# Residual rows of four tiles read back and turned by VectorE instead of transposed by TensorE

## The chip, the cores and the metric

The kernel runs on one core of one Trainium2 chip. The metric is device time in microseconds (us) of one execution; lower is better. Five engines work side by side, each through its own program in order: TensorE (PE, and PEld for its weight loads), VectorE (DVE), ScalarE (ACT), GpSimd (POOL), and SyncE (SP), which here only issues transfers (DMAs). They wait for one another through semaphores.

## The reference

One encoder layer in float32 over 1312 tokens (two sequences of 272 and 1040 rows, each with 16 meta tokens), model width 1024:

```python
x += W_out [ PoolMixer(u) | biMLSTM(q,k,v,o,gates) ],  (u,q,k,v,o,gates) = RMSNorm(x) @ W_in
x += ExpertChoiceSwiGLU(RMSNorm(x))

aff = jax.nn.softmax(jnp.matmul(t, w_router).astype(jnp.float32), axis=-1)
gate, idx = lax.top_k(aff.T, cap)
xe = t[idx]
hid = jax.nn.silu(jnp.einsum('ecd,edf->ecf', xe, w_gate)) * jnp.einsum('ecd,edf->ecf', xe, w_up)
ye = jnp.einsum('ecf,efd->ecd', hid, w_down) * gate[..., None].astype(hid.dtype)
```

Each of 16 experts chooses its `cap` best tokens of each sequence, so the router needs the logits of every token of a sequence before that sequence's choice is complete. A final RMSNorm follows.

## The kernel before

**Tiles and stages.** The tokens lie in 11 tiles of 128 rows (`NT` = 11; the last holds 32). Until about 612 us the kernel does the first norm, the input projection, the convolution, and the recurrent mixer in two passes of two heads. The *output projection* follows, from 612 to 780 us, one tile at a time in the order of `ORDER_B` (tiles 2 to 10, then 0 and 1; below, "tile n" is the n-th in this order, 0 to 10). Then the chosen tokens are gathered, and the experts run until about 1660 us.

**One tile of the output projection** is 16 matmuls of 128x512 on PE (`project`, two halves of eight). ScalarE copies each half out of its bank (`take_sum`), GpSimd adds the residual input rows (`add`, which counts `x2_ready`), weighs them by the norm's factor (`weigh`) and makes the reciprocal root; ScalarE scales the result (`scale`, `t_ready`). SP stores the residual rows (`acc_d`, "residual") and the normed rows (`t_d`, "ffn_in").

**The router** needs the residual rows with features on the partitions. PE transposes them (`transpose_x`, 8 transposes of 128x128), ScalarE copies these (`halves`), and PE multiplies by the router's weights (`partial_logits`, then `logits`). All of that is put between the projection matmuls of the next tile, in written order. After tile 6 (`STEP_A`) the affinities of the first tiles are complete, and VectorE begins to rank them (`rank`, rounds of MAX8, FIND_INDEX8, MATCH_REPLACE8).

**Mixer features.** For tiles 3 to 10 the mixer's rows are stored to `y_d` and `y1_d` and read back as quarter rows, so that VectorE can turn them in 32x32 blocks (`load_y` on SP, `turn_y` on VectorE, in the order of `TURNS`; "turn j" is the j-th of these). PE's `mixer_ready(n)` waits for the tile's turn and for its pooled features; before, also for the residual input rows (`x3_in`).

**SP's order in a tile.** In loop step n SP issues `load_y(n + 5)` (8 transfers), `load_pool(n + 2)`, `load_x3(n + 2)` (which waits until tile n is added), then in steps 0, 1, 2 a load of 2 MB of expert weights, then the two stores of tile n. SP waits in order: what stands behind a waiting transfer waits too.

**The start.** PE warms up on the identity (`warm`), multiplies the diagonal of the row factors (`token_factors`), and starts the first projection when VectorE has scaled the features (`h_ready`) and the first weights (`w_slot_in[0]`, 1600 KB) are in.

Of the kernel before, what the change touches and what calls it, by code (L numbers as in the profile page):

```python
# [21 lines left out]
P = 128  # L22
# [55 lines left out]

HALF_TILES = (NT - 1) // 2
# [20 lines left out]
def bank_plan():  # L100
# [24 lines left out]
    for n in range(NT):  # L125
        normed = [("tT", n - 1, 0), ("tT", n - 1, 1)] if n else []
        mixer = [("yT", n + 1)] if n + 1 < HELD else []
        parts, sums = ([("lp", n - 1)], [("lg", n - 1)]) if n else ([], [])
# [5 lines left out]
        elif n == SHORT:  # L134
            keys += mixer + normed + [("wo", n, 1)] + parts
        elif n == NT - 1:
            keys += normed + parts + [("wo", n, 1)] + sums + [("tT", n, 0)]
        else:
            keys += normed + parts + mixer + [("wo", n, 1)] + sums
# [35 lines left out]
def encoder_program(nc, x_prompt, x_sample, meta, g1, w_in, conv_w, conv_b, gate_b, pool_w, pool_scale,  # L175
# [12 lines left out]
    with ctx:  # L188
# [132 lines left out]
        ones_set = sem("ones_set")  # L321
        hh_ready, hh_sq = sem("hh_ready"), sem("hh_sq")
# [66 lines left out]
        y_apart = [arena[:, 31744 + n * 2 * PAIR:31744 + (n + 1) * 2 * PAIR] for n in range(NT - APART)]  # L389
        y1_t = [area("W", PAIR, shift=2 * Y_W + 2 * D + s * PAIR) for s in range(2)]  # L390
# [7 lines left out]
        g2c_in = sem("g2c_in")  # L398
# [26 lines left out]
        y1_out, y_turned = sem("y1_out"), sem("y_turned")  # L425
        x3_in = [sem("x3_in0"), sem("x3_in1")]
        g2_in, wr_in = sem("g2_in"), sem("wr_in")
# [29 lines left out]
        def load_y(sp, j):  # L457
# [3 lines left out]
            if j >= 2:  # L461
                sp.wait_ge(y_turned, j - 1)
            for src, to in ((y_d, y_t[j % 2][:, D_POOL:Y_W]), (y1_d, y1_t[j % 2]))[0:1 + (n >= HELD)]:
                quarters = src[rows, :].rearrange("(g t) (q f) -> q t g f", t=32, q=4)
                for q in range(4):
                    sp.dma_start(to[32 * q:32 * q + 32, :].rearrange("p (g f) -> p g f", g=4), quarters[q]).then_inc(y_in[j % 2], 16)

# [8 lines left out]
        def load_pool(sp, n):  # L476
# [3 lines left out]
            sp.dma_start(pooled(n).rearrange("p (j t) -> p j t", j=2), pool_d.rearrange("(j p) t -> p j t", p=P)[:, :, tile_cols(ORDER_B[n])]).then_inc(x3_in[n % 2], 16)  # L480
# [9 lines left out]
        def x3_count(n):  # L490

            return 16 * sum(1 + len(x_rows[ORDER_B[a]]) for a in range(n % 2, n + 1, 2))
# [49 lines left out]
        with nc.Block() as block:  # L542

            @block.sync
            def _(sp):
# [27 lines left out]
                def load_x(i):  # L573
                    if i == NT - 1:
                        sp.wait_ge(zeroed, 1)
                    for p0, src in x_rows[i]:
                        sp.dma_start(xin[i][p0:p0 + src.shape[0], :], src).then_inc(x_in[i], 16)
                    sp.dma_start(hT[:, :, tile_cols(i)], x_flipped.rearrange("p (k t) -> p k t", k=KT)[:, :, tile_cols(i)]).then_inc(tile_in[i], 16)
# [75 lines left out]
                sp.dma_start(g2b, g2[0:1, :].to_broadcast([P, D])).then_inc(g2_in, 16)  # L654
                sp.dma_start(wr, w_router[0].rearrange("(k p) e -> p k e", p=P)).then_inc(wr_in, 16)
                sp.dma_start(g2c[:, :], g2[0, :].rearrange("(k p) -> p k", p=P), allow_slow_non_contiguous=True).then_inc(g2c_in, 16)
# [10 lines left out]
                for n in range(HELD, NT):  # L667
                    i = ORDER_B[n]
                    sp.wait_ge(y_scaled_b, n + 1)
                    sp.dma_start(y1_d[i * P:(i + 1) * P, :], og[:, i, :, :].rearrange("p h d -> p (h d)")).then_inc(y1_out, 16)  # L670
                sp.wait_ge(y1_out, 16 * (NT - HELD))
# [7 lines left out]
                for n in range(NT):  # L679
# [8 lines left out]
                    if n in (0, 1, 2):  # L688
                        load_expert((1, 4, 5)[n])
                    if n == NT - BT - 1:  # L690
                        sp.wait_ge(y1_out, 16 * (NT - HELD))
# [5 lines left out]
                    sp.dma_start(t_d[i * P:(i + 1) * P, :], t_t[n % 2]).then_inc(t_out[n % 2], 16)  # L697
                for h in range(2):
# [27 lines left out]
            def _(pool):  # L726
# [201 lines left out]
                def weigh(n, h):  # L928
# [3 lines left out]
                    if n + h == 0:  # L932
                        pool.wait_ge(g2_in, 16)
# [102 lines left out]
            def _(act):  # L1036
# [382 lines left out]
                for n in range(NT - 1):  # L1419
# [13 lines left out]
                    if n:  # L1433
                        halves("tT", n - 1, tT_t)
                        if n != STEP_A:
# [1228 lines left out]
```

## Time and profile before

| | |
|---|---|
| median of 3 runs | 1680.69 us (1679.47 to 1681.07) |
| profiled execution | 1679.3 us, span of the trace 1677.5 us |
| TensorE busy | 1645.9 us, 98% of the span |
| VectorE, ScalarE, GpSimd busy | 520.5, 397.5, 506.5 us |
| mean granted TensorE clock | 0.996 |

The profiled execution is 1.4 us under the median; 1.8 us of it lie outside the span. A busy share says how long an engine had work, not that the end of the kernel hung on it: that is read from what ended the idle time before an instruction.

### The profile page before, as it was taken

What the parts mean: (1) busy time and instruction counts of PE and PEld (TensorE: products, weight loads), DVE (VectorE), ACT (ScalarE), POOL (GpSimd) and SP (SyncE); (2) the same over time, 40 slices, a digit from 0 to 9 for tenths busy, and PEclk for the clock granted to TensorE, in tenths of its full rate; (3) what the DMA queues carried; (4) which work ended last, traced back from release to release, by engine and by line L of the source; (5) the groups of instructions that cost most, each with busy time, mean ns of one, the idle gap of its engine ahead of it and who ended that gap; (6) DMA issues with size and microseconds to landing.
All of it is one profiled execution on the core that took longest, in us unless ns stands there. A gap on an engine that the chain in (4) does not pass through costs nothing.

```text
span 1677.5 us, 25754 instructions
## 1 busy us (share of the span) xinstructions
PE 1645.9 (98%) x10340; PEld 1417.2 (84%) x10340; DVE 520.5 (31%) x1130; ACT 397.5 (24%) x907; POOL 506.5 (30%) x465
## 2 busy tenths in 40 slices
PE   9999999999999999999999999999999999999996
PEld 6556698866898864446999999999999999999996
DVE  5575344763312661099111110111011110111105
ACT  3335134323222434354011011110111011110115
POOL 0073132631230453342133223322233132322220
PEclk9999999999999999999999999999999999999998
DMA  9311113311111649433688779787788778787794
GB/s 301 94 54 39 38 39 85 89 68 65 38 32 33 200 116 303 147 102 126 236 253 313 242 231 297 253 299 232 244 284 288 265 234 280 245 316 237 233 317 195
DMA packets 199846, 312.99 MB, mean 187 GB/s; under 512 B 23573, under 2 KB 88517, under 8 KB 199393
## 3 DMA queue, kind: packets, MB, share of 16 engines
q1 hardware_dynamic: 181872, 286.45, 49.7%
q0 software_dynamic: 17904, 25.62, 7.6%
q8 instruction: 43, 0.70, 0.2%
q14 instruction: 27, 0.21, 0.0%
HBM read 277.39 MB, written 34.64 MB: 186 GB/s over the span
## 4 chain that ended last, share of the span: by engine, by line
PE 95%; DVE 2%; ACT 1%; issue 1%; POOL 0%; DMA 0%; DVEq 0%; SPq 0%; ACTq 0%; POOLq 0%
PE bank L2537 33%; PE bank L2554 16%; PE bank L2238 9%; PE bank L2441 8%; PE bank L2265 8%; PE bank L2158 3%; PE bank L2194 2%; PE bank L2286 2%; PE bank L2359 2%; PE bank L2340 2%; PE bank L2204 1%; PE bank L2202 1%; PE bank L2574 1%; PE bank L2349 1%; PE bank L2206 1%
## 5 line engine op out<-in xcount | busy, mean ns | idle before, releaser
L2537 PE MATMUL bank<-arena 128*128 128x164 f32 x4096 | 573.0, 303 | 0.5 <-DVE arena L2034 0.5
L2537 PEld LDWEIGHTS bank<-arena 128*128 128x128 f32 x4096 | 570.8, 190 | 0.7 <-DVE arena L2034 0.7
L2554 PE MATMUL bank<-arena 128*128 128x164 f32 x1920 | 269.6, 303 | 0.0
L2554 PEld LDWEIGHTS bank<-arena 128*128 128x128 f32 x1920 | 268.0, 190 | 0.0
L2044 DVE TENSOR_TENSOR arena<-bank,arena 128x328 f32<-128x328 f32 x64 | 32.0, 500 | 527.5 <-ACT arena L1476 517.6
L1001 POOL DMA_INDIRECT residual<-arena,cur_scatter x90 | 140.7, 1563 | 180.1 <-ACT arena L1487 157.3
L2238 PE MATMUL bank<-arena 128*128 128x400 f32 (+1 forms) x560 | 159.7, 448 | 0.0
L2238 PEld LDWEIGHTS bank<-arena 128*128 128x128 f32 x560 | 107.1, 191 | 52.1
L2441 PE MATMUL bank<-arena 128*128 128x512 f32 x320 | 145.0, 599 | 4.1 <-issue 2.3
L1476 ACT ACTIVATE arena<-bank 128x328 f32<-128x328 f32 x64 | 28.4, 444 | 478.9 <-PE bank L2537 478.8
L2265 PE MATMUL bank<-arena 128*128 128x192 f32 x840 | 137.7, 325 | 0.2 <-ACT arena L1042 0.2
L2265 PEld LDWEIGHTS bank<-arena 128*128 128x128 f32 x840 | 136.5, 189 | 1.0 <-ACT arena L1042 0.5
L986 POOL COPY cur_gather<-idx_q 128x6 uint32 (+1 forms) x15 | 2.8, 189 | 368.8 <-DVE arena L2039 353.7
L2441 PEld LDWEIGHTS bank<-arena 128*128 128x128 f32 x320 | 58.0, 190 | 66.5 <-issue 65.1
L1487 ACT ACTIVATE arena<-arena,gate_q 128x256 f32<-128x256 f32 x90 | 37.5, 495 | 271.4 <-DVE arena L2051 271.4
L1736 DVE TENSOR_TENSOR arena<-arena,bank 128x192 f32<-128x192 f32 (+3 forms) x125 | 51.6, 413 | 158.7 <-PE bank L2265 90.1
L990 POOL DMA_INDIRECT arena<-ffn_in,cur_gather x90 | 86.8, 965 | 35.4 <-issue 22.8
L2051 DVE STREAM_TRANSPOSE arena<-bank 128x384 f32<-128x384 f32 x60 | 35.0, 583 | 201.0 <-PE bank L2554 201.0
L1673 DVE SCALAR_TENSOR_TENSOR arena<-arena,par 128x272 f32<-128x272 f32 (+1 forms) x48 | 44.6, 970 | 46.5 <-ACT arena L1147 46.0
L2158 PE MATMUL bank<-arena 128*128 128x400 f32 x160 | 57.4, 500 | 1.1 <-DVEq L1594 1.1
L795 POOL TENSOR_TENSOR arena<-arena 128x768 f32<-128x768 f32 x22 | 34.0, 1544 | 60.8 <-DMA arena<-state_rows 60.8
L1710 DVE SCALAR_TENSOR_TENSOR arena<-arena,spc,bank 128x193 f32<-128x193 f32 x120 | 42.7, 412 | 21.8 <-PE bank L2204 21.8
(280 smaller groups left out, 1592.9 us busy)
## 6 DMA issues: line engine op xcount, KB each, us to landing
arena<-in_w_up SPq DMA_DIRECT2D x32, 2048.0 KB, 13.3
arena<-in_w_down SPq DMA_DIRECT2D x32, 2048.0 KB, 10.9
arena<-in_w_gate SPq DMA_DIRECT2D x32, 2048.0 KB, 7.9
arena<-in_w_in SPq DMA_DIRECT2D x7, 1536.0 KB, 7.4
arena<-in_x_sample SPq DMA_DIRECT2D x14, 512.0 KB, 6.3
arena<-x_features_first SPq DMA_DIRECT2D x11, 512.0 KB, 8.1
arena<-decay_rows SPq DMA_DIRECT2D x22, 256.0 KB, 5.0
arena<-state_rows SPq DMA_DIRECT2D x44, 128.0 KB, 4.3
```

Of the source, the lines that this page charges most:

```text
L990: pool.indirect_dma_start(out=xeq[:, g * QUARTER:(g + 1) * QUARTER], out_offset=None, in_=t_quarters[:, :], in_offset=bass.IndirectOffsetO ...
L1001: pool.indirect_dma_start(out=acc_quarters[:, :], out_offset=bass.IndirectOffsetOnAxis(ap=cur_scatter[:, g:g + 1], axis=0), in_=yeq[:, g * ...
L1487: act.activation(rows, rows, ACT.Copy, scale=gate_q[:, bass.ds(e * GROUPS + g, 1)]).then_inc(gated, 1)
L1673: st.do(dve.scalar_tensor_tensor(o, Z[:, lo + n_seq + n_tap:hi + n_seq + n_tap], par[:, c0:c0 + 1], o, ALU.mult, ALU.add))
L1710: last = dve.scalar_tensor_tensor(new[:, j, :], old[:, j, :], spc[:, a, i:i + 1], ps[b][:, c:c + VW], ALU.mult, ALU.add)
L1736: dve.tensor_tensor(out, a, b(ps[bank_]), ALU.add).then_inc(free[bank_], 1)
L2158: last = pe.matmul(ps[6 + i % 2][:, 0:OGW], hT[:, k, src], Wo[:, k, :], start=k == 0, stop=k == KT - 1)
L2238: last = pe.matmul(ps[b][:, 0:hi - lo], weights[:, k, :], tokens[:, k, lo:hi], start=k == 0 and x[1:] != "2", stop=k == 3, skip_group_chec ...
L2265: last = pe.matmul(ps[b][:, 0:HD], tokens[:, k, tile_cols(t)], weights[:, k, :], start=k == 0 and x[1:] != "2", stop=k == 3, skip_group_ch ...
L2441: last = pe.matmul(ps[b][:, :], mixer(n, k), wout[:, k, 512 * h:512 * h + 512], start=k == 0, stop=k == KT - 1)
L2537: last = pe.matmul(ps[2 * w + fp % 2][:, a * SLOTS:(a + 1) * SLOTS], ring[2 * (fp // 2) + w][:, k, f * P:(f + 1) * P], xeT[:, k, 0:SLOTS], ...
L2554: last = pe.matmul(result_tiles(4 + dp % 2)[:, a, 0:SLOTS], ring[4 + dp // 2][:, k, dt * P:(dt + 1) * P], hidT[:, k, :], start=k == 0, sto ...
```

## The change

There are four edits.

1. For tiles 0 to 3 (`ROWS_TURNED`) PE no longer transposes the residual rows. SP stores them as before, waits until the store has landed (`x2_out`), reads them back as quarter rows in eight transfers (`load_x2`), and VectorE turns them in two STREAM_TRANSPOSEs (`turn_x`). PE's `partial_logits` of these tiles waits for that turn and comes one tile later. VectorE's turns follow `TURN_ORDER`: y6, x0, y7, x1, y8, x2, y9, x3. For the other tiles the feature order of the transposes changes, and the router's weights are loaded in that order.
2. The last turn of mixer rows, which stood between the second and third round of `rank`, stands ahead of the first. PE no longer waits for the residual input rows.
3. The expert load of step 1 moves to step 6, because the read-back uses its space.
4. At the start, the first weights come in two transfers, the norm's factors come earlier, the second warm-up has 6 instead of 14 matmuls, and PE waits for four of the eight feature blocks, then for the rest.

```diff
+ROWS_TURNED = 4
+TURN_ORDER = tuple(("y", j) for j in range(7)) + (("x", 0), ("y", 7), ("x", 1), ("y", 8), ("x", 2), ("y", 9), ("x", 3), ("y", 10))
...
+        x2q = [area("W", D, shift=2 * Y_W + 2 * D + 2 * PAIR + n * D).rearrange("p (g f) -> p g f", g=4) for n in range(2)]
...
+        def load_x2(sp, n):
+
+            i = ORDER_B[n]
+            if n:
+                sp.wait_ge(y_turned, turn_count("x", n - 1))
+            sp.wait_ge(x2_out[n % 2], 16 * (n // 2 + 1))
+            for h in range(2):
+                quarters = acc_d[i * P:(i + 1) * P, 512 * h:512 * h + 512].rearrange("(g t) (q f) -> q t g f", t=32, q=4)
+                for q in range(4):
+                    sp.dma_start(x2q[n % 2][32 * q:32 * q + 32, :, P * h:P * h + P], quarters[q]).then_inc(x_in[i], 16)
...
-                load_x(ORDER_X[0])
+                load_rows(ORDER_X[0])
                 sp.dma_start(g1c[:, :], g1[:, :]).then_inc(params_in, 16)
-                sp.dma_start(Wo[:, :, :], w_first.rearrange("p (k n) -> p k n", k=KT)).then_inc(w_slot_in[0], 16)
-                load_x(ORDER_X[1])
+                load_features(ORDER_X[0])
+                sp.dma_start(Wo[:, 0:4, :], first[:, 0:4, :]).then_inc(first_in, 16)
+                load_rows(ORDER_X[1])
+                sp.dma_start(Wo[:, 4:8, :], first[:, 4:8, :]).then_inc(w_slot_in[0], 16)
+                load_features(ORDER_X[1])
...
-                    if n in (0, 1, 2):
+                    if n in (0, 2):
                         load_expert((1, 4, 5)[n])
+                    if n == ROWS_TURNED + 2:
+                        sp.wait_ge(y_turned, turn_count("x", ROWS_TURNED - 1))
+                        load_expert(4)
...
                     sp.dma_start(t_d[i * P:(i + 1) * P, :], t_t[n % 2]).then_inc(t_out[n % 2], 16)
+                    if n < ROWS_TURNED:
+                        load_x2(sp, n)
...
+                def turn_x(n):
+
+                    dve.wait_ge(x_in[ORDER_B[n]], 16 * len(x_rows[ORDER_B[n]]) + 128)
+                    if n > 1:
+                        multiplied(dve, ("lp", n - 2))
+                    to = tT_t[n % 2].rearrange("p (h k g s) -> p h g k s", h=2, k=4, g=4)
+                    for h in range(2):
+                        st.do(dve.transpose(to[:, h, :, :, :], x2q[n % 2][:, :, P * h:P * h + P].rearrange("p g (s k) -> p g k s", k=4)))
...
-                for j in range(2, NT - 1):
-                    turn_y(j)
+                for what, j in TURN_ORDER[2:-1]:
+                    (turn_y if what == "y" else turn_x)(j)
                 softmax_first(0, STEP_A - 1)
                 softmax_last(0)
+                turn_y(NT - 1)
                 for g in (0, 1):
                     read_out(dve, ("af", g))
-                rank(0, 0, 2)
-                turn_y(NT - 1)
-                rank(0, 2, rounds - 4)
+                rank(0, 0, rounds - 4)
...
-                    pe.wait_ge(h_ready, i + 1)
+                    pe.wait_ge(h_ready, KT * i + 4)
                     if i == 0:
-                        pe.wait_ge(w_slot_in[0], 16)
+                        pe.wait_ge(first_in, 16)
...
-                warm(14, 5)
+                warm(6, 5)
...
-                    pe.wait_ge(x3_in[n % 2], x3_count(n))
-                    pe.wait_ge(y_turned, TURNS.index(n) + 1)
+                    pe.wait_ge(pool_in[n % 2], 16 * (n // 2 + 1))
+                    pe.wait_ge(y_turned, turn_count("y", TURNS.index(n)))
...
-                    read_out(pe, ("tT", n, 1))
+                    if n < ROWS_TURNED:
+                        pe.wait_ge(y_turned, turn_count("x", n))
+                    else:
+                        read_out(pe, ("tT", n, 1))
...
-                    elif n:
-                        project(n, 0, {3: lambda: transpose_x(n - 1), 6: lambda: partial_logits(n - 1)})
+                    elif n > ROWS_TURNED:
+                        between = {3: lambda: transpose_x(n - 1), 6: lambda: partial_logits(n - 1)}
+                        if n == ROWS_TURNED + 1:
+                            between[0], between[2] = lambda: partial_logits(n - 2), lambda: logits(n - 2)
+                        project(n, 0, between)
                         transpose_y(n + 1)
                         project(n, 1, {0: lambda: logits(n - 1)})
+                    elif n > 1:
+                        project(n, 0, {6: lambda: partial_logits(n - 2)})
+                        transpose_y(n + 1)
+                        project(n, 1, {0: lambda: logits(n - 2)})
```

Three places in the order of instructions show what this does. Names in brackets are the semaphores that an instruction waits for.

**SP, steps 0 and 1 of the output projection's loop.** Before, from the expert load of step 0 to the stores of step 1:

```order
L677 DMA arena<-in_w_up 128x8x512
L695 DMA residual<-arena 128x1024 [waits x2_ready]
L697 DMA ffn_in<-arena 128x1024 [waits t_ready]
L466 DMA arena<-mixer_out 32x4x96 [waits y_turned]
L466 DMA arena<-mixer_out 32x4x96 x3
L466 DMA arena<-mixer_out_late 32x4x96 x4
L480 DMA arena<-pool_features 128x2x128
L488 DMA arena<-in_x_sample 128x1024 [waits x2_ready]
L677 DMA arena<-in_w_down 128x8x512
L695 DMA residual<-arena 128x1024 [waits x2_ready]
```

Now:

```order
L710 DMA arena<-in_w_up 128x8x512
L731 DMA residual<-arena 128x1024 [waits x2_ready]
L733 DMA ffn_in<-arena 128x1024 [waits t_ready]
L489 DMA arena<-residual 32x4x128 [waits x2_out0]
L489 DMA arena<-residual 32x4x128 x7
L474 DMA arena<-mixer_out 32x4x96 [waits y_turned]
L474 DMA arena<-mixer_out 32x4x96 x3
L474 DMA arena<-mixer_out_late 32x4x96 x4
L503 DMA arena<-pool_features 128x2x128
L511 DMA arena<-in_x_sample 128x1024 [waits x2_ready]
L731 DMA residual<-arena 128x1024 [waits x2_ready]
```

The eight reads of the residual rows, with a wait for the landing of the store (`x2_out0`), stand ahead of the mixer rows of turn 6; the expert load `in_w_down` of step 1 is gone from here.

**VectorE, the turns from y6 on.** Before, the mixer rows of tiles 3, 4, 5 and 6 (turns 6 to 9):

```order
L1693 STREAM_TRANSPOSE arena<-arena 128x4x3x32 [waits dve_step,bank0_full,y_in0]
L1693 STREAM_TRANSPOSE arena<-arena 128x4x3x32
L1693 STREAM_TRANSPOSE arena<-arena 128x4x3x32 [waits dve_step,bank7_full,y_in1]
L1693 STREAM_TRANSPOSE arena<-arena 128x4x3x32
L1693 STREAM_TRANSPOSE arena<-arena 128x4x3x32 [waits dve_step,bank5_full,y_in0]
L1693 STREAM_TRANSPOSE arena<-arena 128x4x3x32
```

Now, the same turns with the residual rows (`x_in`, 128x4x4x32) between them:

```order
L1739 STREAM_TRANSPOSE arena<-arena 128x4x3x32 [waits dve_step,bank6_full,y_in0]
L1739 STREAM_TRANSPOSE arena<-arena 128x4x3x32
L1751 STREAM_TRANSPOSE arena<-arena 128x4x4x32 [waits dve_step,x_in2]
L1751 STREAM_TRANSPOSE arena<-arena 128x4x4x32
L1739 STREAM_TRANSPOSE arena<-arena 128x4x3x32 [waits dve_step,bank0_full,y_in1]
L1739 STREAM_TRANSPOSE arena<-arena 128x4x3x32
L1751 STREAM_TRANSPOSE arena<-arena 128x4x4x32 [waits dve_step,x_in3]
L1751 STREAM_TRANSPOSE arena<-arena 128x4x4x32
```

Each turn of residual rows stands behind the turn of mixer rows ahead of it; `bank` waits are for the projection that last read the place turned into.

**PE, tile 2.** Before, first half of tile 2 with the work on tile 1 in it:

```order
L2441 MATMUL bank<-arena 128x512 [waits bank3_free,bank2_free,y_turned,x3_in0]
L2441 MATMUL bank<-arena 128x512 x3
L2378 MATMUL bank<-ident,arena 128x128 [waits bank4_free,x2_ready]
L2378 MATMUL bank<-ident,arena 128x128 x3
L2378 MATMUL bank<-ident,arena 128x128 [waits bank5_free,x2_ready]
L2378 MATMUL bank<-ident,arena 128x128 x3
L2441 MATMUL bank<-arena 128x512 x3
L2410 MATMUL bank<-arena 32x128 [waits bank6_free,bank5_free]
```

Now, the first half of tile 2 with the work on tile 0 in it:

```order
L2504 MATMUL bank<-arena 128x512 [waits bank5_free,bank7_free,y_turned,pool_in0]
L2504 MATMUL bank<-arena 128x512 x6
L2473 MATMUL bank<-arena 32x128 [waits bank3_free,y_turned,wide_ready]
L2473 MATMUL bank<-arena 32x128 x7
L2504 MATMUL bank<-arena 128x512
```

The eight transposes are gone; the router's matmuls (32x128) now wait for VectorE's count of turns (`y_turned`).

## Rows read from the trace of the kernel before

**Rows 1.** The page: span, and the chain that ended last by engine.

```profile
span 1677.5 us, 25754 instructions
...
PE 95%; DVE 2%; ACT 1%; issue 1%; POOL 0%; DMA 0%; DVEq 0%; SPq 0%; ACTq 0%; POOLq 0%
```

**Rows 2.** Two stretches: length; busy PE, PEld, DVE, ACT, POOL; clock; DMA.

```profile
642.00:658.00 16.00, 16.00 (x60) 7.61 (x59) 1.32 (x2) 6.10 (x14) 5.86 (x8) 1.00 1.06 346
722.00:740.00 18.00, 15.75 (x59) 7.34 (x58) 17.44 (x32) 7.37 (x15) 5.83 (x8) 1.00 0.22 74
```

**Rows 3.** PE in order of time: start, length, line, count, idle before.

```profile
612.52 7.11 PE L2441 MATMUL bank<-arena 128*128 128x512 f32 x16 [0.78 <-ACT arena L1336]
619.46 0.50 PE L2388 MATMUL bank<-ident,arena 128*128 128x128 f32 x3
619.80 10.46 PE L2441 MATMUL bank<-arena 128*128 128x512 f32 x24
630.10 1.04 PE L2378 MATMUL bank<-ident,arena 128*128 128x128 f32 x8
630.97 2.74 PE L2441 MATMUL bank<-arena 128*128 128x512 f32 x6
633.64 0.64 PE L2410 MATMUL bank<-arena 128*32 128x128 f32 x16
...
661.65 1.04 PE L2378 MATMUL bank<-ident,arena 128*128 128x128 f32 x8
...
698.94 8.83 PE L2441 MATMUL bank<-arena 128*128 128x512 f32 x20
```

**Rows 4.** SP's queue in order of time: start, length of issue, line, count.

```profile
634.26 1.85 SPq L466 DMA_DIRECT2D arena<-mixer_out_late  x4
...
637.62 0.58 SPq L695 DMA_DIRECT2D residual<-arena  x1
...
653.77 4.34 SPq L466 DMA_DIRECT2D arena<-mixer_out_late  x4
...
660.26 0.35 SPq L488 DMA_DIRECT2D arena<-in_x_sample  x1
```

**Rows 5.** Landing of the stores issued at 637.6, 661.1, 676.3, 780.6.

```profile
DMA to landing us min/median/max: 11.3/11.3/11.3
...
DMA to landing us min/median/max: 10.9/10.9/10.9
...
DMA to landing us min/median/max: 5.1/5.1/5.1
...
DMA to landing us min/median/max: 2.6/2.6/2.6
```

**Rows 6.** Mixer rows read back between 632.3 and 636.1: KB each, us to landing.

```profile
arena<-mixer_out_late SPq DMA_DIRECT2D x5, 48.0 KB, 1.9
```

**Rows 7.** VectorE in order of time.

```profile
637.64 1.31 DVE L1693 STREAM_TRANSPOSE arena<-arena 128x384 f32<-128x384 f32 x2 [2.51 <-DMA arena<-mixer_out_late]
...
723.07 1.28 DVE L1693 STREAM_TRANSPOSE arena<-arena 128x384 f32<-128x384 f32 x2
724.49 0.93 DVE L1921 MAX8 arena<-arena 16x8 f32<-16x752 f32 x1
```

**Rows 8.** The clock: warm-up matmuls; last matmuls; stretches behind them.

```profile
1.99 5.74 PE L2172 MATMUL bank<-ident 128*128 128x128 f32 x26 [1.99 <-POOL ident L731]
7.90 3.29 PE L2172 MATMUL bank<-ident 128*128 128x128 f32 x28
...
1663.36 0.44 PE L2612 MATMUL bank<-ident,arena 128*128 128x128 f32 x2 [0.18 <-ACT arena L1524]
...
1666.50:1667.00 0.50, 0.00 (x0) 0.00 (x0) 0.33 (x3) 0.21 (x2) 0.00 (x0) 0.50 0.07 16
```

**Rows 9.** The start, ScalarE and PE in order of time.

```profile
17.17 1.06 ACT L1086 ACTIVATE arena<-arena 128x1024 f32<-128x1024 f32 x1 [3.40 <-DMA arena<-in_x_prompt]
...
19.51 0.38 PE L2142 MATMUL bank<-arena 128*128 128x128 f32 x2
```

More of the change, by code:

```diff
@@ L125, in bank_plan @@
     for n in range(NT):
-        normed = [("tT", n - 1, 0), ("tT", n - 1, 1)] if n else []
+        normed = [("tT", n - 1, 0), ("tT", n - 1, 1)] if n > ROWS_TURNED else []
         mixer = [("yT", n + 1)] if n + 1 < HELD else []
-        parts, sums = ([("lp", n - 1)], [("lg", n - 1)]) if n else ([], [])
+        m = n - 1 if n > ROWS_TURNED else n - 2
+        parts, sums = ([("lp", m)], [("lg", m)]) if m >= 0 else ([], [])
+        early = [("lp", n - 2), ("lg", n - 2)] if n == ROWS_TURNED + 1 else []
         keys.append(("wo", n, 0))
@@ L138, in bank_plan @@
         else:
-            keys += normed + parts + mixer + [("wo", n, 1)] + sums
+            keys += early + normed + parts + mixer + [("wo", n, 1)] + sums
     keys += [("tT", NT - 1, 1), ("lp", NT - 1), ("lg", NT - 1), ("af", 3), ("ix", 0), ("ix", 1), ("ix", 2)]
@@ L466, in load_y, with turn_count @@
                     sp.dma_start(to[32 * q:32 * q + 32, :].rearrange("p (g f) -> p g f", g=4), quarters[q]).then_inc(y_in[j % 2], 16)
+        def turn_count(what, n):
+            return TURN_ORDER.index((what, n)) + 1
+        def load_x2(sp, n):
[7 more added lines that the diff above has]
+                    sp.dma_start(x2q[n % 2][32 * q:32 * q + 32, :, P * h:P * h + P], quarters[q]).then_inc(x_in[i], 16)
         def head_features(n):
@@ L479, in load_pool @@
                 multiplied(sp, ("wo", n - 4, 1))
-            sp.dma_start(pooled(n).rearrange("p (j t) -> p j t", j=2), pool_d.rearrange("(j p) t -> p j t", p=P)[:, :, tile_cols(ORDER_B[n])]).then_inc(x3_in[n % 2], 16)
+            sp.dma_start(pooled(n).rearrange("p (j t) -> p j t", j=2), pool_d.rearrange("(j p) t -> p j t", p=P)[:, :, tile_cols(ORDER_B[n])]).then_inc(pool_in[n % 2], 16)
         def load_x3(sp, n):
@@ L490, in x3_count @@
         def x3_count(n):
-            return 16 * sum(1 + len(x_rows[ORDER_B[a]]) for a in range(n % 2, n + 1, 2))
+            return 16 * sum(len(x_rows[ORDER_B[a]]) for a in range(n % 2, n + 1, 2))
         fourfold = arena[0:NE, 20 * D:20 * D + 2 * GROUPS * P].rearrange("p (w g s) -> p w g s", w=2, g=GROUPS)
@@ L1432, in _ @@
                         act.activation(small[:, 91:92], small[:, 94:95], ACT.Exp)
-                    if n:
+                    if n == ROWS_TURNED + 1:
+                        take_partial(n - 2)
+                        take_logits(n - 2)
+                    if n > ROWS_TURNED:
                         halves("tT", n - 1, tT_t)
-                        if n != STEP_A:
-                            scale(n - 1)
+                    if n and n != STEP_A:
+                        scale(n - 1)
+                    if n > ROWS_TURNED:
                         take_partial(n - 1)
+                    elif n > 1:
+                        take_partial(n - 2)
                     if n in SOON:
@@ L1586, in _ @@
                     dve.wait_ge(tile_in[tile], 16)
+                    if i == 0:
+                        dve.wait_ge(params_in, 16)
                     multiplied(dve, ("x", i))
@@ L2155, in output_gate @@
                         for k in range(KT):
+                            if k == 4:
+                                pe.wait_ge(h_ready, KT * (i + 1))
+                                if i == 0:
+                                    pe.wait_ge(w_slot_in[0], 16)
                             if k == (2 if i else 6) and i + 1 < NT:
@@ L2398, in transpose_x @@
                 def transpose_x(n, parts=(0, 1)):
-                    transposes("tT", n, lambda k: x2[n % 2][:, k * P:(k + 1) * P], x2_ready, parts)
+                    transposes("tT", n, lambda k: x2[n % 2][:, 512 * (k // 4) + k % 4:512 * (k // 4) + 512:4], x2_ready, parts)
                 def partial_logits(n):
```

48 lines of the change are left out of this document (29 added, 19 removed).

## The prediction

> **What bounds the kernel now.** I read the page first: 95% of the chain that ended last is TensorE's work [rows 1]. So whatever takes work from PE counts, and so does whatever makes PE wait. The change works in two places, at the start and in the output projection; I went on to the stretches and the order of time there. In the projection of tile 2 PE is busy for 16.00 of 16.00 us, VectorE for 1.32, and the transfers run at the limit, 346 GB/s with a DMA share over 1 [rows 2]. From 722 on VectorE is the full engine, 17.44 of 18.00 us with the ranking, and PE is idle for the 2.25 us that its 15.75 leave [rows 2]. So up to the first ranking the projection hangs on PE, and behind it on VectorE. A microsecond that PE loses ahead of the ranking is lost to the end; one that it gains behind it is gained only if VectorE gains too.
>
> **What is taken away.** Eight transposes take PE from 630.10 to 630.97, 0.87 us [rows 3]. Four tiles make 3.5 us. The two copies of each tile on ScalarE go too, but ScalarE has room there.
>
> **What is added: a round trip through memory.** PE executes in order, so the question for each of the four tiles is: when does PE reach the router's matmuls, and when is VectorE's turn done?
>
> *Tile 0, PE's side.* Sixteen matmul records (eight matmuls) take 6.94 us (612.52 to 619.46), three mixer transposes 0.34 [rows 3]. Tile 0 ends at 619.80 + 6.93 = 626.7. Tile 1 without transposes of residual rows takes 6.93 + 0.34 + 6.93 = 14.2 and ends at 640.9; seven matmuls of tile 2 take 6.1. PE stands at the router's matmuls at **647.0**.
>
> *Tile 0, the other side.* SP issued the store at 637.62 [rows 4]; nothing ahead of it in SP's order changes. It landed 11.3 us later [rows 5], at 648.9, because 2 MB of expert weights were queued ahead of it; the change leaves that load there. SP now waits for this landing, and what is queued behind the wait is the read-back and then the mixer rows of turn 6. Four reads of mixer rows take 1.85 us to issue with the queue free [rows 4], so eight reads take 3.7, and so do the eight for turn 6: 656.3. The last lands 1.9 us later [rows 6], 658.2. VectorE turns the mixer rows first, 1.31 us for two pieces of 384 columns [rows 7]; two pieces of 512 I put at 4/3 of that, 1.75 (bounds: 1.3 if the width were free, 2.6 if twice). The turn is done at **661.3**. PE waits 14.3 us.
>
> By the Trainium skill, "DMA: Bandwidth & Descriptors", section "Anatomy of one DMA", a transfer costs about 2.0 us plus its bytes over 436 GB/s; the page fitted this on GpSimd's path. With 3.28 MB up to the store's end that is an estimate of 9.5 us against the 11.3 measured, so the measurement decides; by the page the wait would be 1.8 us shorter.
>
> *The clock.* No stall of this length is in the projection before. Behind the kernel's last matmul, from 1663.8 on, the granted clock stands at 0.50 by 1666.5, that is 1.2 instead of 2.4 GHz [rows 8]. The first 26 warm-up records, out of idleness, take 5.74 us; 28 of the same take 3.29 later, so 26 would take 3.05 [rows 8]. Coming back thus costs at most 2.7 us; part of the 5.74 is PE's wait for VectorE, and I take 2.0 (bounds 0 and 2.7). The short 2.25 us wait before left the clock at 1.00 [rows 2].
>
> The Trainium skill, "TensorE: Matmul & The Clock Gate", section "Why this matters for your kernels", advises against idle gaps of PE between bursts of matmuls because the clock then falls to half. By that rule the first two waits pay the 2.0 us each; if none paid, the sum would be 2 to 4 us lower.
>
> *Tile 2's end.* Router's matmuls 0.6 [rows 3], one matmul, eight more, logits 0.1: 8.5 us, plus 2.0 for the clock: 671.8.
>
> *Tile 1.* SP goes on at 656.3 with the pooled features and input rows (0.9) and the store at 657.2. No expert load is ahead of it now, so I take the 5.1 us of the store at 676.3, which had none either [rows 5]: 662.3; sixteen issues 7.4, landing 1.9: 671.6. The mixer turn ahead of it also needs tile 2's projection done, 671.8; turns 3.05: 674.9. PE comes at 671.8 + 6.1 = 677.9. No wait. Tile 3 ends at 686.4.
>
> *Tile 2.* SP's load of input rows waits for tile 2's addition, 2.1 us behind its last matmul (before, tile 2 ended four matmuls ahead of 661.65, at 658.1 [rows 3], and this load was issued at 660.26 [rows 4]): 673.9; the expert load of step 2 follows, then the store at 674.8. With 2 MB ahead it takes the 10.9 us of before [rows 5]: 685.7, plus 7.4, 1.9 and 3.05: 698.05. PE comes at 692.5 and waits 5.6; the clock again 2.0. Tile 4 ends at 708.6.
>
> *Tile 3.* SP is through with tile 2 at 693.1, stores at 694.0, landed 699.1, issued 706.5, landed 708.4. The mixer turn ahead waits for tile 4's end, 708.6; done at 711.7. PE wants it behind one matmul of tile 5, at 709.5: 2.2 us. This one doesn't depend on the transfers, since both turns (3.05 us) fit nowhere but behind tile 4's end.
>
> Tile 5 then has two sets of router's matmuls and logits (1.4), fifteen matmuls (13.0) and its transposes (0.87) left, 15.3, and ends at 727.0; before, at 698.94 + 14 records of 0.433 = 705.0 [rows 3]. **22.0 us later.** The terms alone give nearly the same: waits 22.1, clock 4.0, transposes -3.5 make 22.6; the walk leaves out 0.6 of small gaps between instructions.
>
> **What is moved.** The late turn stood between two ranking rounds, 723.07 to 724.49 [rows 7]. Ahead of the ranking VectorE waits for ScalarE anyway, so the ranking chain gets 1.4 us shorter. PE's 2.25 us wait goes with it, but behind it VectorE ends last (its 17.44 busy us of 18.00 [rows 2]); so -1.4, at most -2.3. That PE no longer waits for the input rows adds nothing for the same reason. The expert load of step 6 is needed only at the gather, some 80 us on; if it weren't covered it would cost 11 us once.
>
> **The start.** PE's shorter warm-up lets it begin up to 16 records, 1.9 us, earlier. But it must pass the factors of the third tile, whose rows land at 17.17; PE got there at 19.51 [rows 9]. The same bytes are queued ahead of those rows as before, so I take 0; if the rows come earlier at most -1.9, if the additional transfer delays them +0.6.
>
> **Sum.** 22.0 - 1.4 = +20.6 on the profiled execution's 1679.3: 1699.9; with its 1.4 us to the median, **1701**.
>
> **Rivals.**
> *Only the first wait is long.* If the store of tile 2 landed in 5.1 instead of 10.9 us, VectorE would be ready at 692.3, before PE; tile 4 would end at 701.0, tile 3's turn be done at 706.4, tile 5 end at 721.7: +16.7 - 1.4, about 1696; without any clock loss 1694. For it: fewer bytes are queued than before. Against: the 2 MB are still ahead.
> *The reads issue slowly.* With the transfers full, four reads took 4.34 us to issue instead of 1.85 [rows 4]. At 7 us for eight, all four tiles wait: about 1720. Against: SP waits for the store, so the queue is nearly empty when it reads.
> *All but the last is hidden: not slower.* If the turn of tile 0 were done before 647.0, and the others likewise, -3.5 - 1.4 + 2.2 gives 1678, with the start's gain 1676. It decides at a store that lands before 634.6, ahead of its issue. Even at the shortest landing of the trace, 2.6 us [rows 5], PE would wait 5.6. So this holds only if PE's order or SP's isn't what I read.
> *The change doesn't do what it says.* If VectorE's turn weren't what PE waits for, the waits would be gone and the case above holds.
>
> **How the numbers follow.** A difference under 0.2% (3.4 us) can't be told from none here. The forecast 0.62 (own range 1696 to 1707), only the first wait 0.17, slow issue 0.10, hidden 0.07, others 0.04. To leave out 2 in 10, the range runs from 1690 to 1711. Slower 0.92, within 0.2% 0.05, faster 0.03.
>
> **What would show it.** After: PE idle about 14 us ahead of the first router matmuls, released by VectorE's transposes; about 6 and 2 us ahead of the third and fourth, none ahead of the second; the granted clock below 1.00 behind the first; the first ranking round about 22 us later than before, and no mixer turn in it; PE at the third tile's factors at 19.5 again. I am wrong if PE passes the first router matmuls without a wait, which means that the store's landing isn't on the path.

## The result and the profile after

The changed kernel takes 1704.39 us (median of four runs, 1702.64 to 1706.20), the kernel before on the same chip 1680.08: ratio 1.0144, interval 1.0132 to 1.0156. It is slower by some 24 us. The profiled execution is the longest of the four, 1706.2 us.

The page of the changed kernel, span and chain as in [rows 1]:

```profile
span 1704.3 us, 25682 instructions
...
PE 88%; DVE 6%; issue 2%; ACT 2%; DMA 1%; SPq 1%; POOL 0%; DVEq 0%; ACTq 0%; POOLq 0%
```

The span is 26.8 us longer, and in the chain VectorE's share went from 2 to 6%, that of the transfers and of SP's queue from 0 to 1% each. TensorE's waits of the changed kernel (what it waited for: us, times, longest):

```profile
PE bank L2473 <- issue: 14.1, 1, 14.1
PE bank L2473 <- DVEq L1753: 8.4, 2, 5.5
```

L2473 is the router's matmul of `partial_logits`, L1753 the signal behind `turn_x`. TensorE of the changed kernel in order of time, the same stretch as [rows 3]:

```profile
612.54 7.11 PE L2504 MATMUL bank<-arena 128*128 128x512 f32 x16 [0.78 <-ACT arena L1374]
...
661.04 1.08 PE L2473 MATMUL bank<-arena 128*32 128x128 f32 x16 [14.10 <-issue]
662.05 3.78 PE L2504 MATMUL bank<-arena 128*128 128x512 f32 x4
665.63 0.44 PE L2480 MATMUL bank<-arena 128*128 128x16 f32 x2
665.91 12.36 PE L2504 MATMUL bank<-arena 128*128 128x512 f32 x28
678.21 0.64 PE L2473 MATMUL bank<-arena 128*32 128x128 f32 x16
678.78 1.98 PE L2504 MATMUL bank<-arena 128*128 128x512 f32 x4
...
698.46 1.08 PE L2473 MATMUL bank<-arena 128*32 128x128 f32 x16 [5.46 <-DVEq L1753]
...
713.55 0.80 PE L2473 MATMUL bank<-arena 128*32 128x128 f32 x16 [2.95 <-DVEq L1753]
714.28 3.48 PE L2504 MATMUL bank<-arena 128*128 128x512 f32 x4
...
724.84 8.83 PE L2504 MATMUL bank<-arena 128*128 128x512 f32 x20
```

Tile 0 starts where it did, at 612.5. Then TensorE waits 14.10, 0, 5.46 and 2.95 us for the turns of tiles 0 to 3, 22.5 in all, and behind each wait the same four records take 3.78 or 3.48 us instead of 1.98. The last row stood at 698.94 before [rows 3], so 25.9 us are lost by here. The stretches behind the waits, and one behind the ranking (columns as in [rows 2]):

```profile
662.00:667.00 5.00, 5.00 (x13) 2.39 (x10) 0.00 (x0) 1.76 (x5) 1.85 (x2) 0.59 0.39 112
699.00:704.00 5.00, 5.00 (x19) 2.32 (x12) 0.00 (x0) 1.34 (x4) 1.42 (x2) 0.53 0.50 156
714.00:719.00 5.00, 5.00 (x19) 2.45 (x12) 0.00 (x0) 0.55 (x2) 0.40 (x3) 0.67 0.41 147
...
822.00:829.00 7.00, 6.64 (x46) 6.62 (x47) 1.91 (x6) 1.28 (x1) 2.17 (x2) 0.76 0.31 98
```

The granted clock is the third number from the end: 0.59, 0.53 and 0.67 where [rows 2] had 1.00. SP's queue, to be read beside [rows 4]:

```profile
637.64 0.59 SPq L731 DMA_DIRECT2D residual<-arena  x1
...
648.44 3.64 SPq L489 DMA_DIRECT2D arena<-residual  x8
652.13 1.85 SPq L474 DMA_DIRECT2D arena<-mixer_out  x4
654.02 1.85 SPq L474 DMA_DIRECT2D arena<-mixer_out_late  x4
```

The reads go out 10.8 us behind the issue of the store (11.3 in [rows 5]), at 0.46 us each; the mixer rows follow. VectorE, to be read beside [rows 7]:

```profile
657.43 1.26 DVE L1739 STREAM_TRANSPOSE arena<-arena 128x384 f32<-128x384 f32 x2 [18.45 <-DMA arena<-mixer_out_late]
658.84 2.05 DVE L1751 STREAM_TRANSPOSE arena<-arena 128x512 f32<-128x512 f32 x2
...
709.87 1.28 DVE L1739 STREAM_TRANSPOSE arena<-arena 128x384 f32<-128x384 f32 x2 [11.51 <-PE bank L2504]
711.37 2.08 DVE L1751 STREAM_TRANSPOSE arena<-arena 128x512 f32<-128x512 f32 x2 [0.22 <-DVE arena L1739]
...
741.18 1.29 DVE L1739 STREAM_TRANSPOSE arena<-arena 128x384 f32<-128x384 f32 x2
743.17 0.93 DVE L1978 MAX8 arena<-arena 16x8 f32<-16x752 f32 x1 [0.69 <-ACT arena L1374]
...
781.11 1.17 DVE L1959 TENSOR_TENSOR arena<-arena,smx 128x48 f32<-128x48 f32 x1
```

VectorE waits for the landing, turns the mixer rows first, then the residual rows, and TensorE goes on 0.15 us later (the turn of tile 0 ends at 660.89), behind the turn of tile 3 0.10 us later. For the first wait the profile names no releaser (`issue`, above); that it was the turn is read from these times and from the runs below that move the turn. The first ranking round starts at 743.17 against 717.26, 25.9 us later, with the late turn ahead of it.

### The profile page after: what moved, and what is told of

It is laid out like the page before. It is cut to its first block, busy times and chain, and to the rows that moved or that the text cites. A ratio compares the mean times of both kernels' runs of the same rounds, so it can differ in the third digit from the quotient of the medians.

```text
span 1704.3 us, 25682 instructions
## 1 busy us (share of the span) xinstructions
PE 1650.0 (97%) x10292; PEld 1417.5 (83%) x10292; DVE 529.6 (31%) x1138; ACT 393.9 (23%) x899; POOL 507.1 (30%) x465
## 4 chain that ended last, share of the span: by engine, by line
PE 88%; DVE 6%; issue 2%; ACT 2%; DMA 1%; SPq 1%; POOL 0%; DVEq 0%; ACTq 0%; POOLq 0%
PE bank L2607 33%; PE bank L2624 16%; PE bank L2298 9%; PE bank L2325 8%; PE bank L2504 4%; PE bank L2218 3%; PE bank L2254 2%; PE bank L2346 2%; PE bank L2419 2%; PE bank L2400 1%; DVE arena L1980 1%; DVE arena L1978 1%; PE bank L2264 1%; DVE arena L1982 1%; PE bank L2262 1%
## 5 line engine op out<-in xcount | busy, mean ns | idle before, releaser
L2504 PE MATMUL bank<-arena 128*128 128x512 f32 x320 | 149.5, 616 | 0.8 <-ACT arena L1374 0.8
L962 POOL TENSOR_TENSOR arena<-arena 128x512 f32<-128x512 f32 x21 | 23.0, 1094 | 107.5 <-ACT arena L1419 107.1
```

Of the source, the lines that this page charges most:

```text
L2504: last = pe.matmul(ps[b][:, :], mixer(n, k), wout[:, k, 512 * h:512 * h + 512], start=k == 0, stop=k == KT - 1)
```

## The experiments

**The start by itself.** Only the fourth edit, in the kernel before.

```diff
-                sp.dma_start(Wo[:, :, :], w_first.rearrange("p (k n) -> p k n", k=KT)).then_inc(w_slot_in[0], 16)
+                sp.dma_start(Wo[:, 0:4, :], first[:, 0:4, :]).then_inc(first_in, 16)
...
+                sp.dma_start(Wo[:, 4:8, :], first[:, 4:8, :]).then_inc(w_slot_in[0], 16)
...
-                warm(14, 5)
+                warm(6, 5)
...
```

Expected: 

> The kernel before with the edits of the start alone (first weights in two transfers, 6 instead of 14 warm-up matmuls, PE waits for four feature blocks first). Theory (the loss is PE's wait for the round trip in the output projection): no change, 1680 us within 1.5, because PE stands at the third tile's factors at 19.4 to 19.5 us in either kernel. Rival (the shorter warm-up costs clock or the additional transfer delays the rows, and part of the 24 us is lost here): 1683 or more. A gain of up to 1.9 us, to 1678, if the rows of the third tile aren't what PE waits for.

Measured: 1679.65 us, ratio 0.9997 (0.9987 to 1.0007). No change: TensorE's matmuls on the third tile's factors stand at 19.56, before at 19.51 [rows 9].

**The late turn by itself.** Only the second edit's move, in the kernel before.

```diff
+                turn_y(NT - 1)
...
-                rank(0, 0, 2)
-                turn_y(NT - 1)
-                rank(0, 2, rounds - 4)
+                rank(0, 0, rounds - 4)
```

Expected: 

> The kernel before with the late turn alone moved ahead of the ranking. Theory: the ranking chain loses the 1.4 us of the two transposes, so 1678.7 us (-1.4, at most -2.3), and PE's wait of 2.25 us ahead of tile 7 is gone from the trace. Rival, from the changed kernel's trace, in which the ranking stage got only 0.6 us shorter: -0.6, which this timing can't tell from none. Other rival: the turn delays the first ranking round, +1.3.

Measured: 1678.58 us, ratio 0.9989 (0.9980 to 0.9999). From the first ranking round to the transposes of the ranks it is 77.69 us (717.75 to 795.44), before 78.96 (717.26 to 796.22): 1.27 gained. The sign and the size of the edit are as the theory has it.

**The expert loads later.** The changed kernel, without the two 2 MB loads among the stores.

```diff
-                    if n in (0, 2):
-                        load_expert((1, 4, 5)[n])
+                    if n in (ROWS_TURNED, ROWS_TURNED + 1):
+                        load_expert((1, 5)[n - ROWS_TURNED])
```

Expected: 

> The changed kernel with the two expert loads of 2 MB of steps 0 and 2 moved behind the read-backs, to steps 4 and 5. Theory (the store's landing is on the path, and it is late because of the bytes ahead of it): the first store lands in about 5 us instead of 10.8, PE's first wait falls from 14.1 to about 8, the third tile's wait of 5.5 goes to 0, the fourth's is 3 to 5; in all 11 to 14 us less, about 1691. Rival (the bytes don't matter; the issue of the reads and the order of turns alone make the wait): waits as they were, 1704. Second rival (late weights stall the experts): waits shorter, but 1700 or more, with the loss behind 825 us.

Measured: 1691.75 us, ratio 1.0074 (1.0056 to 1.0092). SP's queue in its trace:

```profile
636.11 0.43 SPq L731 DMA_DIRECT2D residual<-arena  x1
636.58 0.44 SPq L733 DMA_DIRECT2D ffn_in<-arena  x1
641.07 3.64 SPq L489 DMA_DIRECT2D arena<-residual  x8
```

The reads go out 5.0 us behind the store instead of 10.8. The first wait is 7.74 us, the third tile's is gone, the fourth tile's is 4.57. So the 2 MB ahead of the store are 6.4 us, somewhat under half, of the first wait and all of the third tile's.

**Residual rows ahead of mixer rows.** The changed kernel, where VectorE and SP take x0 before y6, and so on.

```diff
-TURN_ORDER = tuple(("y", j) for j in range(7)) + (("x", 0), ("y", 7), ("x", 1), ("y", 8), ("x", 2), ("y", 9), ("x", 3), ("y", 10))
+TURN_ORDER = tuple(("y", j) for j in range(6)) + (("x", 0), ("y", 6), ("x", 1), ("y", 7), ("x", 2), ("y", 8), ("x", 3), ("y", 9), ("y", 10))
```

Expected: 

> The changed kernel with each turn of residual rows put ahead of the turn of mixer rows on VectorE (one line of the table of turns); transfers as they are. Theory (the eight issues for the mixer rows, their landing and their turn lie inside the chain, 5 us of it): first wait 9 instead of 14.1, third tile's 3 instead of 5.5, fourth's 2 instead of 3; about 1692. Rival (landing of the store alone decides): first wait 13 or more, about 1702. Second rival (mixer rows come too late for their own tiles): router waits as forecast, but PE waits ahead of tiles 3 to 6 instead, and the sum stays at 1704.

Measured: 1696.02 us, ratio 1.0096 (1.0079 to 1.0112). VectorE's turns of tiles 0 and 3 in its trace:

```profile
651.22 2.05 DVE L1751 STREAM_TRANSPOSE arena<-arena 128x512 f32<-128x512 f32 x2 [14.34 <-DMA arena<-residual]
...
699.50 2.04 DVE L1751 STREAM_TRANSPOSE arena<-arena 128x512 f32<-128x512 f32 x2 [9.48 <-DMA arena<-residual]
```

Now the landing of the residual rows themselves ends VectorE's wait. The waits of TensorE are 8.47, 0, 1.39 and 4.81 us. The first fits the 9 expected; the third tile's is shorter than the 3 expected, and the fourth's is 4.81 instead of 2, so that the time stayed above the 1692 expected. From tile 0's start (610.55 here, 612.54 in the changed kernel) TensorE reached the matmuls of tile 3 11.8 us earlier than in the changed kernel (86.29 against 98.06), the turn ended only 9.9 earlier (90.99 against 100.91).

**Both together.**

Expected: 

> Both single edits that shortened waits put together: the expert loads leave the stretch of the reads, and VectorE turns x of a tile ahead of its last y. Theory (two causes in a row set each wait, the landing of the reads and then VectorE's order; either alone left 12.3 and 14.7 us of waits, both together should leave a first wait of 2 to 3 us and a fourth of 1.5 to 4.6 us): 1679 to 1685 us, within 0.3% of the kernel before. Rival (one cause, and the second edit finds nothing left): as the better of the two alone, about 1691 us.

Measured: 1683.35 us, ratio 1.0016 (1.0007 to 1.0025); waits 2.81, 0, 0 and 2.64 us. The effects add, so the causes stand in a row. What is left of them is the round trip as such: store, landing, reads, landing, turn.

**The waits filled.** The changed kernel with matmuls of the identity where TensorE waits.

```diff
+                        keep_busy((54, 0, 20, 9)[n], ("lp", n))
```

Expected: 

> The changed kernel with 54, 0, 20 and 9 identity matmuls put ahead of the partial products of tiles 0 to 3, so that TensorE works where it waited 14.1, 0, 5.5 and 2.95 us; it does no other useful work. Theory (part of the loss is the clock after each wait: 662 to 667, 699 to 704 and 714 to 719 us of the changed kernel run at a granted 0.59, 0.53 and 0.67): the turns end where they ended, what is left of each wait is short, the clock stays near 1.00 behind it, and the time falls by 3.5 to 6 us, to 1698 to 1701 us. Rival (the half clock behind a wait costs the path nothing, since the next tile waits for its reads anyway): within 1 us of the changed kernel, 1703 to 1705.

 The changed kernel once more: 

> The changed kernel again, on the same chip as the others of this group, so that a few us can be told apart. Every theory: 1702 to 1706 us.

Measured: 1702.61 us, ratio 1.0138 (1.0122 to 1.0153); the changed kernel again 1704.88, ratio 1.0144 (1.0129 to 1.0160). So 2.3 us, neither the theory's 3.5 to 6 nor the rival's none, and the two intervals overlap, so the times decide nothing. The rows say more:

```profile
659.06 0.64 PE L2474 MATMUL bank<-arena 128*32 128x128 f32 x16 [2.62 <-DVEq L1753]
...
673.91 0.65 PE L2474 MATMUL bank<-arena 128*32 128x128 f32 x16
...
694.13 0.65 PE L2474 MATMUL bank<-arena 128*32 128x128 f32 x16 [0.95 <-DVEq L1753]
...
709.38 1.08 PE L2474 MATMUL bank<-arena 128*32 128x128 f32 x16 [3.60 <-DVEq L1753]
```

From the first router matmuls to the second it is 14.85 us against 17.17 in the changed kernel: behind the first wait 2.3 us come back. From the third to the fourth it is 15.25 against 15.09: TensorE is there earlier, but tile 3's turn isn't, and the wait takes what the clock gave. So a half clock costs what follows only where no later wait stands ready to swallow it. The fill ahead of the fourth was too short; the 3.60 us that were left show the half clock again.

Over the whole stretch nothing is left of the gain. From tile 0's start to the row of 20 records ahead of the ranking it is 112.06 us (609.98 to 722.04); the two traces of the changed kernel have 112.30 and 111.93. The first router matmuls came 0.6 to 0.9 us later (the eight reads took 4.45 us to issue instead of 3.64), and from the fourth router matmuls to that row it took 12.66 us against 11.29. What this profiled execution is shorter by lies elsewhere: it started tile 0 more than 2 us earlier, and 44 identity records ahead of the experts took 5.18 instead of 6.81 us. So the half clock behind a single wait is shown; that filling the waits makes the kernel faster is not.

**The router's matmuls later.** Both edits above, and TensorE takes the partial products of tile n half a tile later, its logits in tile n + 3.

```diff
-                            between[0], between[2] = lambda: partial_logits(n - 2), lambda: logits(n - 2)
+                            between[0], between[4] = lambda: logits(n - 3), lambda: partial_logits(n - 2)
+                            after = {0: lambda: logits(n - 2), 1: lambda: logits(n - 1)}
...
-                        project(n, 0, {6: lambda: partial_logits(n - 2)})
+                        project(n, 0, {2: lambda: logits(n - 3)} if n > 2 else {})
                         transpose_y(n + 1)
-                        project(n, 1, {0: lambda: logits(n - 2)})
+                        project(n, 1, {6: lambda: partial_logits(n - 2)})
```

Expected: 

> As the kernel with both edits, and the router's matmuls of the turned tiles are put half a tile later in TensorE's order (tile n's partial products in the second half of tile n+2, its logits in tile n+3). Theory (nothing is wrong with reading back and turning on VectorE but its lateness): no wait ahead of the partial products of tiles 0 to 3, the clock stays at 1.00, and what is left is what the change saves, some 3.5 us of transposes on TensorE and 0.6 to 1.4 us by the late turn: 1674 to 1678 us, ratio 0.996 to 0.999. Rival (the extra reads or the turns delay other work of VectorE and SP, so that the wait shows up elsewhere, ahead of the ranking above all): 1681 us or more.

Measured: 1680.76 us, ratio 0.9997 (0.9988 to 1.0006), between the theory's 1678 and the rival's 1681, and not by the rival's mechanism, which put the wait ahead of the ranking. Three waits are gone, and the one for tile 3 is left:

```profile
691.60 2.05 DVE L1758 STREAM_TRANSPOSE arena<-arena 128x512 f32<-128x512 f32 x2 [10.45 <-DMA arena<-residual]
```

```profile
693.76 1.08 PE L2480 MATMUL bank<-arena 128*32 128x128 f32 x16 [5.31 <-DVEq L1760]
```

Its store was issued at 679.43; 14.3 us later TensorE could go on. For tile 3 the matmuls had been moved by four projection matmuls only, for the other tiles by eight.

**Tile 3's later still.** Its partial products in the second half of tile 5, its logits in tile 6.

```diff
-                            between[0], between[4] = lambda: logits(n - 3), lambda: partial_logits(n - 2)
-                            after = {0: lambda: logits(n - 2), 1: lambda: logits(n - 1)}
+                            between[0] = lambda: logits(n - 3)
+                            after[4] = lambda: partial_logits(n - 2)
```

Expected: 

> As the kernel with the router's matmuls put half a tile later, and the partial products of tile 3 another half tile later still (second half of tile 5, logits in tile 6), since their turn, ended by the landing of the read back rows some 14 us after the store, was the one wait left (5.31 us, and a granted clock below 1.00 behind it). Theory (the lateness of the turns is the whole price): no wait of TensorE ahead of partial products of tiles 0 to 3, 6 to 7.5 us less than the run with that wait in it (1680.76), 1673 to 1676 us, ratio 0.995 to 0.998, below both kernels. Rival (another wait comes up behind it, or work moved into tile 6 delays the ranking): 1678 us or more.

Measured: 1674.97 us, ratio 0.9967 (0.9955 to 0.9979), faster than both kernels. The projection of its first six tiles in one stretch:

```profile
612.00:700.00 88.00, 88.00 (x293) 40.12 (x292) 25.36 (x40) 29.65 (x72) 38.40 (x52) 1.00 0.61 183
```

TensorE is busy for 88.00 of 88.00 us at a clock of 1.00. From tile 0's start to the experts' first matmul it is 188.11 us (610.30 to 798.41), before 192.04 (612.52 to 804.56): the 3.5 us of transposes and about half a microsecond of the late turn are gained at last. Of the 6.2 us between the spans of the two traces (1671.3 for 1677.5) the other 2.2 lie ahead of tile 0. So the round trip costs nothing where nobody waits for it.

**The second softmax a round earlier.** VectorE's row at 781.11 above is the second softmax's subtraction; in the kernel before it took 0.21 us. GpSimd of the changed kernel beside it:

```profile
780.95 1.27 POOL L974 TENSOR_TENSOR arena<-arena 128x512 f32<-128x512 f32 x1 [0.24 <-POOLq L964]
```

GpSimd's addition ends at 782.22, VectorE's subtraction at 782.28. The edit, in the kernel of the last experiment:

```diff
-                rank(0, 0, rounds - 4)
+                rank(0, 0, rounds - 5)
                 softmax_first(1, STEP_B - 1)
-                rank(0, rounds - 4, rounds - 3)
+                rank(0, rounds - 5, rounds - 4)
                 softmax_last(1)
-                rank(0, rounds - 3, rounds)
+                rank(0, rounds - 4, rounds)
```

Expected: 

> As the kernel before it in this group, and VectorE takes the first and second half of the second softmax one round of the ranking (2.9 us) earlier, so that its 128x48 subtraction doesn't fall under GpSimd's 128x512 addition of the same tile, behind which it took 1.10 to 1.17 us instead of 0.21 in all traces of the changed kernel. Theory (the two engines exclude each other for these operations, and the late turn's gain was eaten by it): that row takes 0.21 us again and the time falls by 0.5 to 1 us against the kernel before it. Rival (the longer row is something else, such as its own wait for tile 8's logits): the row stays at 1 us or the wait goes to another row, and the time is within 0.3 us.

Measured: 1674.23 us, ratio 0.9965 (0.9952 to 0.9979); by the times alone it can't be told from the one before it. By the rows it can:

```profile
748.70 0.21 DVE L1963 TENSOR_TENSOR arena<-arena,smx 128x48 f32<-128x48 f32 x1
```

The row takes 0.21 us again, well ahead of GpSimd's additions at 749.78 and 751.12, and the ranking 77.79 us (713.35 to 791.14) against 78.34 (711.57 to 789.91). Of the 0.9 gained, 0.3 went into a new wait for the logits of tile 8.

## Why the prediction came out as it did

The forecast was slower, 1701 us; measured were 1704.4, within its range. The mechanism was right; three sizes were off, all in one direction: +26.8 us of span against a forecast of +20.6 (by the medians the difference is 24.3, as the profiled execution was the longest).

**The waits, right in place and nearly in size.** TensorE was to reach tile 0's router matmuls at 647.0 and VectorE to be through at 661.3; it was there at 646.94 and went on at 661.04. Waits forecast: 14.3, none, 5.6, 2.2; measured: 14.10, none, 5.46, 2.95. The residual turn took 2.05 to 2.12 us, not 1.75, so 4/3 by columns was too little; at tile 0 that was made good by reads that went out half a microsecond earlier and landed sooner. That the first wait came out within 0.2 us is in part luck. At tile 3, where both turns stand behind tile 4's end as the prediction said (the wait ahead of 709.87 was ended by tile 4's matmuls), the longer turn makes up part of the longer wait.

By the page of the Trainium skill that the prediction weighed there ("DMA: Bandwidth & Descriptors", "Anatomy of one DMA"), the first wait would by its estimate have been 12.5 us, 1.8 shorter; the 14.10 measured side with the trace of before.

**The clock, too small: this step missed by most.** Forecast was 2.0 us behind each of the first two waits and nothing behind the one at tile 3, because the short wait of before had left the clock at 1.00. From one tile's router matmuls to the next it was 17.17 us behind the first wait (661.04 to 678.21); the run with both edits has 14.73 for an undisturbed tile (665.86 to 680.59), so 2.4. The same difference for tile 2, up to the end of its last 16 records, 12.15 against 9.65, is 2.5. Behind the third wait, 2.95 us long, the two slow rows (0.80 for 0.64, 3.48 for 1.98) make 1.7. Together 6.6 instead of 4.0. Ahead of the ranking 25.9 us are lost instead of 22.0. Of these 3.9 us the clock is 2.6, the waits are 0.4 (22.5 for 22.1), and 0.6 are what the forecast's walk was short of its own terms (22.0 for 22.6). Some 0.1 lies in the transposes of tile 4: eight of them now take 0.95 us (718.68 to 719.63) instead of 0.87; their source is now read in steps of four columns, to which the forecast gave no price and which no run tests by itself. The last 0.2 are not assigned. The filled waits show that these costs aren't independent: without the half clock behind the third tile's wait, the fourth's was longer.

**The late turn, half its size.** Forecast -1.4. By itself it gave 1.27 us; in the changed kernel the ranking took 78.32 us (743.17 to 821.49) against 78.96, so 0.64. The second softmax's subtraction now falls under GpSimd's addition and takes 1.17 instead of 0.21 us. Before, it ended ahead of GpSimd's additions; VectorE's row first, then GpSimd's:

```profile
756.66 0.21 DVE L1902 TENSOR_TENSOR arena<-arena,smx 128x48 f32<-128x48 f32 x1
```

```profile
757.19 1.09 POOL L924 TENSOR_TENSOR arena<-arena 128x512 f32<-128x512 f32 x1 [4.93 <-ACT arena L1381]
758.52 1.27 POOL L936 TENSOR_TENSOR arena<-arena 128x512 f32<-128x512 f32 x1 [0.24 <-POOLq L926]
```

Counted from the first ranking round, the subtraction came 1.5 us earlier (37.94 us for 39.40), but the second of these additions 3.5 us earlier (37.78 for 41.26): TensorE no longer waits 2.25 us for the late turn, nor 1.09 us for input rows. With the late turn alone the subtraction met only the end of the first addition and took 0.43 us. The forecast had looked at no other engine.

**Not in the sum at all.** Between ranking and experts 44 identity matmul records take 6.81 us at a clock of 0.76 (822 to 829), 5.18 before: 1.6 us. After, then before:

```profile
822.56 6.81 PE L2486 MATMUL bank<-ident 128*128 128x128 f32 x44
```

```profile
797.29 5.18 PE L2423 MATMUL bank<-ident 128*128 128x128 f32 x44
```

The changed kernel shows 6.81 in both its traces, and so do three of its variants (residual rows first, both together, the router's matmuls later); the others show 5.18. The runs don't say what decides it, so it stays open whether the change causes it.

The loss ahead of the ranking, the late turn and these records together make the difference: 3.9 (25.9 for 22.0), 0.8 and 1.6 add up to 6.3 of the 6.2 us, by rounding. **The start** gave nothing, as forecast: the trace after has

```profile
17.26 1.06 ACT L1124 ACTIVATE arena<-arena 128x1024 f32<-128x1024 f32 x1 [5.63 <-DMA arena<-in_x_prompt]
```

against 17.17 in [rows 9]: the landing of the third tile's rows sets the pace whatever TensorE does ahead of it.

**The rivals.** That the change might not do what it says, or be hidden, fell with the first wait. The slow issue of reads showed once in the trace after, 4.47 us for eight instead of 3.64, ahead of tile 1's turn, where TensorE didn't wait. That only the first wait be long didn't hold: the store of tile 2, issued at 675.0, took 10.7 us to land. It is the case once the expert loads are moved, save the fourth tile's: 1691.75 us, 4 less than that rival's price, since without the loads the first wait fell too.

## What to carry to other kernels

When work moves from a busy engine to an idle one by way of memory, compare two clock times for each tile, when the result is ready and when the in-order engine asks for it; the engine's saving counts only once the second lies behind the first. Here a round trip of 23 us (the store's issue at 637.64 to TensorE going on at 661.04), 14 of which TensorE waited, turned a gain of 4 us into a loss of 24. With the store's queue cleared of other transfers, the residual rows turned first and the consumer moved by half a tile to a tile, the gain was there. Price a wait of TensorE with the half clock behind it, also a short one: behind 2.64 us it fell here, behind 2.62 it stayed. That price is paid in full only if no later wait takes it up. And look at what the other engines do at the times to which a moved step shifts its neighbours.

## What the runs showed of the hardware

- Behind a wait of 2.95 us the granted clock was 0.67 from 714 to 719 us, and 3.48 us went into what takes 1.98. Behind the waits of 2.81 and 2.64 us of the run with both edits the same four records took 3.39 and 3.16. Behind the 2.25 us of before the clock had been 1.00 [rows 2], and behind the 2.62 us left of the first wait in the run with the waits filled it was 1.00 too (1.98 us). So the length of a wait alone doesn't tell these cases apart.
- In nine traces the subtraction of the second softmax began under an addition of GpSimd, and in each it ended 0.06 or 0.07 us behind that (782.28 and 782.22 in the changed kernel; 756.17 and 756.11 with the late turn alone). In the three where it began under none, before, the start alone and the softmax a round earlier, it took 0.21. How much longer it got depended on how far the addition had come: 1.10 to 1.17 us in eight traces, 0.43 with the late turn alone. The Trainium skill, "SBUF — State Buffer", section "SBUF: two separate sides", says that the two engines share a pair of ports, as an exclusive lock for a whole instruction, where VectorE's operation has two inputs in SBUF and GpSimd's reads SBUF. These rows agree.
- Turning 512 columns took VectorE 1.03 us, 384 columns 0.65 (two in 2.05 and in 1.31): 1.6 times the time for 1.33 times the columns.
- With the same code ahead of it, tile 0 started between 609.98 and 612.54 us in the traces of the changed kernel and its variants. A difference of 2 us between two executions says nothing; the stretches above are therefore taken from a start in the same trace.
